# Loading and norming x ahead of the modulation weights in a fused two-block kernel

## The diff under test

The load of x is issued ahead of the first modulation half. ScalarE squares x right after the silu, ahead of the third group of small rows; the four `lam_in` loads move behind the splits of units 0 and 1; unit 2 is split in two halves on ScalarE and VectorE, with the operand's lower blocks (k from 4) between them; and the copy of the second modulation half comes ahead of that split. On TensorE the transposes of x stand ahead of the last product of the first modulation half, the first tile of unit 1 stands ahead of the second half's products, and unit 2 is multiplied in two parts. The squares of the context follow `x_hi((6, 7))` on ScalarE. The row transposes move from bank 5 to bank 3.

```diff
--- before.py
+++ after.py
@@ -164,7 +164,7 @@
          ("n_ffn1", TILED), ("ffn1", {"part": 3}),
          ("n_rg", TILED), ("n_final", {"rstd": 1}), ("rg", SPLIT), ("rg_out", PRODUCT), ("n_kv", TILED), ("n_att", {"tr": 2 * KT, **SPLIT}),
          ("ao", {"tr": 2 * KT, "hi": 6, "lo": 6}), ("att_out", PRODUCT), ("n_last", RESCALED)]
-HALVED = [0, BASE["out"] + 5, BASE["ffn0"] + 2, BASE["pw1"] + 1, BASE["pw1"] + 2, BASE["pw2"] + 5, BASE["ffn1"] + 2, BASE["rg_in"] + 1, BASE["rg_in"] + 2,
+HALVED = [0, 2, BASE["out"] + 5, BASE["ffn0"] + 2, BASE["pw1"] + 1, BASE["pw1"] + 2, BASE["pw2"] + 5, BASE["ffn1"] + 2, BASE["rg_in"] + 1, BASE["rg_in"] + 2,
           BASE["rg_out"] + 5, BASE["kv"] + 2, BASE["att_in"] + 6, BASE["att_in"] + 7, BASE["att_in"] + 8, BASE["att_in"] + 9]
 STEPS_BEFORE = {}
 _seen = {}
@@ -456,9 +456,9 @@
                     return [(v[:, :, g, :], kview(ada[0])[:, 2 * a:2 * a + 2, bass.ds(g * D + 512 * h, 512)]) for g in range(2)]
                 return parts
 
+            sp.dma_start(x[:, :, :], t_in["x"][0].rearrange("(t p) d -> p t d", p=P)).then_inc(sem("x_in"), 16)
             for a in range(4):
                 load_item(a, ada_half(a, 0))
-            sp.dma_start(x[:, :, :], t_in["x"][0].rearrange("(t p) d -> p t d", p=P)).then_inc(sem("x_in"), 16)
 
             in_cols = [lambda j: cols_half(w_in, 0, j), lambda j: cols_pair(w_in, 512, w_in, 3 * DIFF_W, j),
                        lambda j: cols_half(w_in, 768, j), lambda j: cols_half(w_in, 1280, j),
@@ -826,19 +826,17 @@
             act.wait_ge(sem("filled"), 1)
             act.activation(silu_pad[:, :, 0:2], pcol[:, COL["c"]:COL["c"] + 16].rearrange("p (c k) -> p k c", c=2),
                            ACT.Silu).then_inc(sem("silu_pad"), 1)
+            act.wait_ge(sem("x_in"), 16)
+            norm_square("n_x", x, xn)
             load_rows(2)
             act.dma_start(rope[:, :, :, :], t_in["k_rope"].rearrange("(t p) c d -> p t c d", p=P)).then_inc(sem("rope_in"), 16)
             act.wait_ge(sem("ada0_used"), ADA0 // 2)
             act.activation(ada_rows[:, 0, :], bank[0][:, :], ACT.Copy).then_inc(sem("ada0_rows"), 1)
-            act.wait_ge(sem("x_in"), 16)
-            norm_square("n_x", x, xn)
             act.dma_start(four_c[:, :, :], t_in["k_dft64"].rearrange("c p n -> p c n")).then_inc(sem("consts_in"), 16)
             act.wait_ge(sem("filled"), 4)
             for g in range(4):
                 r = 64 * (g % 2)
                 act.dma_start(four_w[r:r + 64, g // 2, r:r + 64], t_in["ev_fourier_w"][0, g]).then_inc(sem("consts_in"), 16)
-            for n, name in enumerate(("ev_lambda_q1", "ev_lambda_k1", "ev_lambda_q2", "ev_lambda_k2")):
-                act.dma_start(lam_in[:, n, :], t_in[name][0:1, :].broadcast_to([P, 64])).then_inc(sem("consts_in"), 16)
 
             def x_hi(ks):
 
@@ -849,13 +847,17 @@
             split_halves(0)
             x_hi(range(4))
             split_hi(1)
-            split_hi(2)
+            for n, name in enumerate(("ev_lambda_q1", "ev_lambda_k1", "ev_lambda_q2", "ev_lambda_k2")):
+                act.dma_start(lam_in[:, n, :], t_in[name][0:1, :].broadcast_to([P, 64])).then_inc(sem("consts_in"), 16)
             act.wait_ge(sem("ada0_used"), ADA0)
             act.activation(ada_rows[:, 1, :], bank[4][:, :], ACT.Copy).then_inc(sem("ada0_rows"), 1)
+            split_half(2, 0)
+            x_hi((4, 5))
+            split_half(2, 1)
+            x_hi((6, 7))
             act.wait_ge(sem("ctx_in"), 16)
             act.wait_ge(*seen("rstd", "n_x", 1))
             norm_square("n_ctx", ctx_x, ctx_junk)
-            x_hi(range(4, KT))
             act.wait_ge(sem("four_gmm"), 1)
             act.activation(four_g[:, :, :, :].rearrange("p c f n -> p (c f n)"), bank[4][:, :], ACT.Copy).then_inc(sem("four_gs"), 1)
 
@@ -1507,20 +1509,15 @@
                 x_low(k + 2)
                 x_low(k + 3)
 
+            norm_stats("n_x", x, xn)
+            rows_turned(1, bank[3])
             ada0_half(0, bank[2])
-            rows_turned(1, bank[5])
-            norm_stats("n_x", x, xn)
             scale_half(0)
             x_quarter(0, 0)
             split_lo(1)
-            split_lo(2)
             ada0_half(1, bank[5])
             scale_half(1)
-            for k in range(4, KT):
-                x_full(k)
-                if k > 4:
-                    x_low(k - 1)
-            x_low(KT - 1)
+            x_quarter(4, 2)
 
             def ctx_operand():
 
@@ -2267,14 +2264,14 @@
                 ins.then_inc(sem("ada0_used"), 1)
 
             pe.wait_ge(sem("silu_pad"), 1)
-            for a in range(4):
+            for a in range(3):
                 ada0_products(a)
+            turn_rows(1, bank[3])
+            turn_norm("n_x", xn, bank[4:8])
+            ada0_products(3)
             pe.wait_ge(sem("ada_sel"), 1)
             pe.wait_ge(sem("ada0_rows"), 1)
             ada0_sums(0, bank[2])
-            turn_rows(1, bank[5])
-            pe.wait_ge(sem("cols_in"), 2)
-            turn_norm("n_x", xn, bank[4:8])
 
             def x_chunk():
 
@@ -2284,12 +2281,13 @@
                 half(0, 0, xT_hi, xT_lo, bank[0:2], s_used, "n_x", range(NT), (2, 3))
 
             x_chunk()
+            pe.wait_ge(sem("ada0_cols"), 2)
+            pe.wait_ge(sem("cols_in"), 2)
+            unit_wait(1)
+            half(1, 0, xT_hi, xT_lo, bank[2:4], None, None, (0,))
             pe.wait_ge(*seen("full", "n_x", 4))
             for a in range(4, ADA0):
                 ada0_products(a)
-            pe.wait_ge(sem("ada0_cols"), 2)
-            unit_wait(1)
-            half(1, 0, xT_hi, xT_lo, bank[2:4], None, None, (0,))
             pe.wait_ge(sem("ada0_rows"), 2)
             ada0_sums(1, bank[5])
             half(1, 0, xT_hi, xT_lo, bank[2:4], s_used, None, (1,))
@@ -2301,8 +2299,10 @@
                     ins = pe.matmul(bank[4][:, 256 * m + P * f:256 * m + P * f + P], four_c[:, m, :], four_w[:, f, :],
                                     start=True, stop=True)
             ins.then_inc(sem("four_gmm"), 1)
+            pe.wait_ge(sem("w_lo_half"), 2)
+            half(2, 1, xT_hi, xT_lo, bank[0:2], None, "n_x", range(NT), (0, 1))
             unit_wait(2)
-            half(2, 1, xT_hi, xT_lo, bank[0:2], s_used, "n_x")
+            half(2, 1, xT_hi, xT_lo, bank[0:2], s_used, "n_x", range(NT), (2, 3))
             pe.wait_ge(sem("four_gs"), 1)
             pe.wait_ge(sem("cols_in"), 3)
             turn_norm("n_ctx", ctx_x, bank[4:8])
```

## What the kernel has to compute

```python
mod_l = split((silu(c) @ ada_w[0] + ada_b[0]), 6)        # 1024 -> 6*1024; the first two are shift and scale
h_l = modulate(rmsnorm(x, mix_norm_g[0]), mod_l[0], mod_l[1])
mod_c = split((silu(c_ctx) @ ada_w[0] + ada_b[0]), 6)
h_c = modulate(rmsnorm(ctx, mix_norm_g[0]), mod_c[0], mod_c[1])
q_l, k_l, v_l, f_l = split_proj(h_l @ w_in)              # w_in: 1024 x 2560
q_c, k_c, v_c, f_c = split_proj(h_c @ w_in)
...                                                      # attention, Fourier mixing, FFN, convolution, second block
```

## Baseline

| | before |
|---|---|
| median of 3 runs | 964.74 us (964.48 to 968.85) |
| profiled execution, its own time | 965.39 us |
| its span in the trace | 963.7 us |
| TensorE busy | 907.8 us (94%) |
| VectorE busy | 738.5 us (77%) |
| ScalarE busy | 468.3 us (49%) |
| DMA in the first 75 us | 26.18 MB, mean 349 GB/s |
| TensorE busy in 40 to 50, 50 to 60, 60 to 80 us | 9.07, 9.68, 20.00 us |
| VectorE busy in 40 to 50, 50 to 60, 60 to 80 us | 7.65, 9.79, 19.49 us |
| granted TensorE clock in 20 to 30 us | 0.66 |

### Profiler output for the unedited kernel

How to read it: one execution, slowest core, us unless ns; L and a number is a source line. 1 busy time by engine, 2 the same in 40 slices (tenths; PEclk the granted TensorE clock), 3 DMA queues, 4 the chain that set the end, 5 groups by cost and what they waited for, 6 DMA issues and landing times.

```text
span 963.7 us, 12490 instructions
## 1 busy us (share of the span) xinstructions
PE 907.8 (94%) x4323; PEld 714.0 (74%) x4323; DVE 738.5 (77%) x1074; ACT 468.3 (49%) x782; POOL 138.2 (14%) x204
## 2 busy tenths in 40 slices
PE   3999999989999999899989999999979999999996
PEld 1687766767888888677567788888867777878885
DVE  1598689888768677879688887678698888876674
ACT  2462358554344443553185444434436876545651
POOL 0001130405001300040001410020001110001000
PEclk9999999999999999999999999999989999999998
DMA  9988753459988889457624798898857446695001
GB/s 349 383 342 285 261 173 98 174 194 358 346 307 302 310 290 320 173 179 242 218 89 157 253 383 309 283 334 294 285 172 267 134 154 218 230 377 179 24 23 44
DMA packets 121238, 229.09 MB, mean 238 GB/s; under 512 B 8666, under 2 KB 64700, under 8 KB 121194
## 3 DMA queue, kind: packets, MB, share of 16 engines
q1 hardware_dynamic: 94800, 141.57, 42.1%
q0 software_dynamic: 24224, 86.32, 25.5%
q10 hardware_dynamic: 2170, 0.64, 0.3%
HBM read 227.43 MB, written 1.08 MB: 237 GB/s over the span
## 4 chain that ended last, share of the span: by engine, by line
PE 73%; DVE 13%; issue 5%; ACT 4%; DMA 2%; POOL 1%; SPq 0%; ACTq 0%; DVEq 0%; POOLq 0%
PE bank L2149 21%; PE bank L2151 20%; PE bank L2150 20%; PE bank L2729 1%; DVE w_lo L1292 1%; DMA x<-x_dram 1%; DVE job_sum L1309 1%; DMA w_land<-ev_w_in_dram 1%; DVE w_lo L1418 1%; DVE x L1374 1%; DVE tmp L1373 1%; ACT w_hi L724 1%; PE bank L2570 1%; PE bank L2230 1%; PE bank L2188 1%
## 5 line engine op out<-in xcount | busy, mean ns | idle before, releaser
L2149 PE MATMUL bank<-w_hi,xT_hi 128*128 128x512 f32 x784 | 317.7, 405 | 11.7 <-DVE xT_lo L1431 4.4
L2151 PE MATMUL bank<-w_hi,xT_lo 128*128 128x512 f32 x784 | 308.8, 394 | 0.0
L2150 PE MATMUL bank<-w_lo,xT_hi 128*128 128x512 f32 x784 | 308.6, 394 | 0.0
L1292 DVE TENSOR_TENSOR w_lo<-w_land,w_hi 128x2048 fp32r<-128x2048 f32 x107 | 246.9, 2312 | 79.9 <-ACT w_hi L724 79.8
L724 ACT ACTIVATE w_hi<-w_land 128x2048 fp32r<-128x2048 f32 x107 | 204.5, 1915 | 113.5 <-PE bank L2151 104.9
L2149 PEld LDWEIGHTS bank<-w_hi,xT_hi 128*128 128x128 f32 x784 | 149.2, 190 | 52.6 <-issue 16.9
L2151 PEld LDWEIGHTS bank<-w_hi,xT_lo 128*128 128x128 f32 x784 | 149.0, 190 | 32.4
L2150 PEld LDWEIGHTS bank<-w_lo,xT_hi 128*128 128x128 f32 x784 | 149.4, 191 | 28.2
L1309 DVE SCALAR_TENSOR_TENSOR job_sum<-a_land,silu_c,job_sum 128x1024 f32<-128x1024 f32 x126 | 162.3, 1288 | 8.8 <-DMA a_land<-mod_w_dram 5.6
L2149 PE MATMUL bank<-w_hi,hT_hi 128*128 128x512 f32 x176 | 69.9, 397 | 2.8 <-DVE hT_lo L1764 2.8
L2151 PE MATMUL bank<-w_hi,hT_lo 128*128 128x512 f32 x176 | 68.7, 390 | 0.0
(11 more groups left out here) (337 smaller groups left out, 1149.9 us busy)
## 6 DMA issues: line engine op xcount, KB each, us to landing
w_land<-ffn_w_dram SPq DMA_DIRECT2D x132, 512.0 KB, 5.6
a_land<-ada_w_dram POOLq DMA_DIRECT2D x40, 1024.0 KB, 5.8
a_land<-mod_w_dram POOLq DMA_DIRECT2D x24, 1024.0 KB, 7.0
w_land<-od_pw_w_dram SPq DMA_DIRECT2D x24, 512.0 KB, 5.1
w_land<-ev_w_in_dram SPq DMA_DIRECT2D x20, 512.0 KB, 10.6
w_land<-ada_w_dram SPq DMA_DIRECT2D x16, 512.0 KB, 9.7
a_land<-kv_mod_w_dram POOLq DMA_DIRECT2D x8, 1024.0 KB, 6.9
w_land<-rg_w_in_dram SPq DMA_DIRECT2D x16, 512.0 KB, 5.2
```

Source lines behind the costliest of these rows:

```text
L1292: dve.tensor_tensor(w_lo[PLACE[u]][:, :], w_land[n % N_LAND][:, :], w_hi[PLACE[u]][:, :].bitcast(F32), ALU.subtract).then_inc(s_lo, 1)
L2149: pe.matmul(dst, hi, whi, start=start, stop=False)
L2150: pe.matmul(dst, hi, wlo, start=False, stop=False)
L2151: return pe.matmul(dst, lo, whi, start=False, stop=stop)
```

## Forecast, written ahead of the run

Input transfers bound the first 40 us or so, then a VectorE chain releases TensorE's dense stretch at 59.69 us. The context's mean coming 2.2 us later gives 964.7 + 2.2 = 966.9 us, range 962.3 to 969.3.

## Timing with the edit

Change in run time: +0.27%.

The changed kernel took 968.58 us (median of 20 runs, 964.64 to 971.28), the kernel before 964.89 us (20 runs, 963.86 to 968.85). The ratio is 1.0027, with a 95% interval of 1.0017 to 1.0036: slower by 2.6 us (0.0027 of 964.89), inside the band of 0.5%; the medians alone lie 3.7 us apart. The profiled execution took 968.58 us, its span is 966.9 us (963.7 before), and TensorE is busy for 908.6 us (907.8 before), so 2.4 of the 3.2 us by which the span grew are time in which TensorE idles.

What follows compares the result with a forecast made beforehand.

Steps and rivals of the forecast that it cites:

- The main cause of the outcome: ScalarE to VectorE, before 59.69 us: context's squares move behind x's upper half, delaying mean, norm, splits and rotation by 2.2 us.
- The term: Context's mean, at 47.63 us before: comes about 2.2 us later, the only amount added to 964.7 us.
- The squares were expected at 48 to 50 us: Context's squares on ScalarE, at 41.80 us before: run behind x's upper half, at about 48 to 50 us.
- that step: Kernel start: modulation weights land last, first weight split at about 23.5 us, first product about 0.8 us later than before.
- priced at 3.65 us: Kernel start, TensorE: x's transposes, 3.65 us at a low clock, run while the modulation weights land.
- What cancelled as forecast: Second modulation half: later weights and a copy no longer behind the third unit's split roughly cancel; x's upper half ready unchanged.
- The way to a faster kernel that the prediction named: Ahead of 42 us: x's upper half 3 us or more sooner, TensorE's gaps close, about 962.5 us; over 0.5% faster: 0.04.

## Afterwards

### Why the prediction was right, and where it was not

**The main cause of the outcome was named.** The prediction said that the squares of the context, moved behind the upper half of x on ScalarE, would bring the context's mean later, and with it a fixed chain on VectorE and the release of TensorE's dense stretch, and it added 2.2 us for this to the time before. The traces show it as far as that product: VectorE idles 1.72 us ahead of the mean in the changed kernel and not at all before, the mean starts at 49.19 instead of 47.63 us, and the product it leads to at 61.26 instead of 59.69. With the squares alone put back ahead of the last two blocks of x, and nothing else undone, the ratio to the kernel before fell from 1.0038 (1.0025 to 1.0052) to 1.0008 (0.9996 to 1.0020) on the same chip: about 2.9 us of the 3.7 us by which the changed kernel was slower there. Two weaker tests agree without deciding: with 1.95 us more of the same delay the ratio was 1.0055 (1.0037 to 1.0072), an interval that meets the changed kernel's, and with the squares moved behind in the kernel before, and nothing else, it was 1.0007 (0.9992 to 1.0022).

**How the delay reaches the end is shown only in part.** At 63 us the changed kernel's trace is 1.58 us behind the one before; at the end it is 3.21 us behind, and the rest arises where the granted clock differs (0.87 in 465 to 505 us, 0.96 before). In a trace with the squares put back, taken beside a second one of the changed kernel, the released product comes no sooner than there (61.17 against 61.03 us), because its first product came 1.86 us later (26.43 against 24.57); its span is 2.5 us shorter all the same, with the clock at 0.96 in 465 to 505 us against 0.87. Over all runs taken beside these two traces the mean granted clock of the two kernels is the same, 0.982. So the place of the squares is shown to cost time, by the medians; whether it does so by the 1.7 us of idle time alone, or also by where the later low stretches fall, is not.

**The term was somewhat too large.** The delay of the mean was put at 2.2 us and is 1.56 us in the trace (49.19 less 47.63). The squares were expected at 48 to 50 us and run at 46.91 to 49.09: the last rounded blocks of x are done on ScalarE about a microsecond sooner than assumed. That the measured 2.6 us lie near the forecast 2.2 is in part luck: half of the traced difference, 1.63 of 3.21 us, arises behind 63 us and was in no term of the sum.

**The first product was forecast 0.8 us later, at 27.0 us, because the modulation weights now land last; that step did not hold for the changed kernel.** In its trace the product starts 1.67 us sooner (24.53 instead of 26.20). The transposes of x were priced at 3.65 us, their time at the low clock, and took 1.91 us; the first weight split came at 21.62, not at about 23.5. In the two traces with only the squares moved back, the same start ran with transposes of 2.64 and 3.31 us, and the first product came at 26.43 and 26.99. The transposes now stand ahead of the last modulation products, and with the clock of the first 20 us their pace moves the first product within a range of 2.5 us.

**What was missed: the low clock behind the new gap.** Before, the transposes ran from 22.39 to 26.04, right ahead of the first product, and only about five products went at 0.43 us each before the clock rose. In the new order TensorE idles 4.09 us there, and 13 products go at that pace, for 0.23 us at full clock. With the gap filled by idle transposes the clock stayed up and the kernel came to a ratio of 1.0012 (1.0000 to 1.0024), 2.5 us under the changed kernel, although VectorE's idle time ahead of the mean was still 1.73 us. In the trace this is worth 0.9 to 1.4 us at the copy of the second modulation half; over the whole span the mean granted clock of those runs is 0.987 instead of 0.982. The Trainium skill, in "TensorE: Matmul & The Clock Gate", section "What's actually happening", says that the array's clock is gated by how busy the engine has been; the traces agree, with 0.66 granted in 20 to 30 us beside the 4.09 us gap in a second trace of the changed kernel, and 1.00 with the gap filled.

**What cancelled as forecast.** The upper half of x was said to be ready about where it was: VectorE ends it at 47.47 against 47.72 us. The third unit's transfer left the path, and the second modulation half is copied 1.8 us sooner (39.30 instead of 41.11), but the two halves of the unit's split on VectorE now lie between the blocks of x, which takes that back. The way to a faster kernel that the prediction named, with the upper half 3 us sooner and the squares in time for it, did not come about: the squares stand behind that half by program order, however early it is.

**What stays open.** Undoing the squares gave back 2.9 us and filling the gap 2.5 us; each of them is known to about 1.7 us either way (the two half-widths of each pair, 0.0013 and 0.0012, added in squares), their sum is over the whole loss, and both together were not tried. Behind 62 us the granted clock falls at different places in each trace, and from the released product to the end the traces differ by up to 3.2 us; whether the place of the squares has a part in that or it is chance was not settled. Nor was it whether chance made the start early in both traces of the changed kernel (first product at 24.53 and 24.57 us) and late in all four traces of its variants (26.09 to 26.99 us).

### What to carry to other kernels

When work on a fast path is reordered, follow the engines that were idle before: an idle ScalarE was doing a small piece of another chain's work (the squares of the context) just in time, and one place later in its program order left VectorE idle for 1.7 us, which a rigid chain of 12 us carried straight to TensorE. Look, for each reordered engine, at which instruction behind the moved block is needed first and by whom. And where a transposition or other filler is taken away from in front of a dense run of products, price the products behind the gap at the low clock. Where single traces differ by as much as the change is worth, take its price from many runs of each kernel, and compare traces from a common event, such as the first product, and not from the start of the span.

### What the runs showed of the hardware that was not expected

The clock at the very start varies from run to run: with the same order of instructions up to there, the 16 transposes of x took 1.91 us in both traces of the changed kernel and 2.55, 2.64, 3.13 and 3.31 us in those of its variants, all between 15.7 and 20.0 us after the start; 2.64 and 3.31 us are two runs of one program. Behind a TensorE gap of 4.1 to 4.2 us, the products started at 0.43 us each and stayed there for 12 to 14 of them; with the gap cut to 1.85 us by filler, the first product came at full pace.
